# Twenty ring places instead of eighteen, the residual rows reloaded at the end, and the last group of the last expert between two tiles and three

## The diff under test

It has three parts. **(a)** `RS` is 20: the first 16 KB of `x1` become ring places 18 and 19 once `x1` is stored. SP waits at n = 18 for the store (`x1_stored`), for ACT's last reading (`xq_ready`) and PE's (`x1_T`). `FREE` becomes 541. **(b)** The residual tiles come back at the end: five loads `xf[t] <- x1_dram` of 512 KB each on ACT's queue, behind `gg_c`, at `w_used >= FREE + 6 + t//2` = 547 to 549. DVE waits for all five (`ld_xf >= 80`) between the two instructions of its first `finish`. **(c)** The order: `LAST` is 0, 1, 2, 3, context; ACT takes two squares, the last silu, three squares; DVE finishes two tiles, does `gated` and `turned` of the last group, finishes three tiles and copies the gains; POOL makes the first two roots before each half of its gathers. A few semaphores are shared (`ld_cache` into `ld_tab`, `silu_ready` into `zero_set`, `idx_ready` into `tab_set`).

```diff
-RS = 18
+RS = 20
-                   E0 + 26624, E0 + 34816, 90112, 32768, 122880, 114688)
+                   E0 + 26624, E0 + 34816, 90112, 32768, 122880, 114688,
+                   RING, RING + 8192)
-        Z = [RING_AT[(FREE - 1 + j) % RS] for j in range(6)]
+        Z = [RING_AT[(FREE - 1 + j) % RS] for j in range(9)]
+        xf = [at(f"xf{t}", Z[6 + t // 2] + t % 2 * 4096, [P, D]) for t in range(NT)]
-        LAST = [0, 1, NL, 2, 3]
+        LAST = [0, 1, 2, 3, NL]
@@ SP
+                if n == 18:
+                    sp.wait_ge(x1_stored, 16 * NT)
+                    sp.wait_ge(xq_ready, NT)
+                    sp.wait_ge(x1_T, NT)
@@ POOL
-            pool.wait_ge(idx_ready, 1)
+            pool.wait_ge(tab_set, 1)
+            def tile_rstd(i):
+                t = LAST[i]
+                pool.wait_ge(f_sq, i + 1)
+                rstd(rsx[:, t:t + 1], ssx[:, t:t + 1], D, EPS).then_inc(f_rs, 1)
+            tile_rstd(0)
             rows_of(ysum_dram[:, :].rearrange("t (n d) -> (t n) d", n=2), zfA, zfB)
+            tile_rstd(1)
             pool.wait_ge(x1_stored, 16 * NT)
             rows_of(x1_dram[:, :], zxA, zxB)
-            for i, t in enumerate(LAST):
-                pool.wait_ge(f_sq, i + 1)
-                rstd(rsx[:, t:t + 1], ssx[:, t:t + 1], D, EPS).then_inc(f_rs, 1)
+            for i in range(2, NT):
+                tile_rstd(i)
@@ ACT
-            for i in range(NT):
+            for t in LAST:
+                act.wait_ge(w_used, FREE + 6 + t // 2)
+                src = x1_dram[2 * t * P:2 * (t + 1) * P, :].rearrange("(p n) d -> p (n d)", n=2)
+                act.dma_start(xf[t][:, :], src).then_inc(ld_xf, 16)
+            for i in range(2):
                 tokens_square(i)
             silu(last, 2)
+            for i in range(2, NT):
+                tokens_square(i)
@@ DVE
-                dve.tensor_tensor(fin[t][:, :], fin[t][:, :], x1[:, home(t), :], ALU.add).then_inc(f_ready, 1)
+                if i == 0:
+                    dve.wait_ge(ld_xf, 16 * NT)
+                dve.tensor_tensor(fin[t][:, :], fin[t][:, :], xf[t][:, :], ALU.add).then_inc(f_ready, 1)
-            for i in range(NT):
+            for i in range(2):
+                finish(i)
+            gated(last, 2)
+            turned(last, 2)
+            for i in range(2, NT):
                 finish(i)
             dve.wait_ge(w_used, FREE + 5)
             half_rows(zgA, gg_l, 64)
             half_rows(zgB, gg_c, 32)
-            gated(last, 2)
-            turned(last, 2)
```

More of the change, by code:

```diff
@@ L332, in program @@
         SH1, SC1, GT1, SH2, SC2, GT2 = (KD * i for i in range(NMOD))
-        ld_par, ld_tab, ld_cache, ld_dft, ld_wo = (
-            sem(n) for n in ("ld_par", "ld_tab", "ld_cache", "ld_dft", "ld_wo"))
+        ld_par, ld_tab, ld_dft, ld_wo = (
+            sem(n) for n in ("ld_par", "ld_tab", "ld_dft", "ld_wo"))
         ld_x = [sem(f"ld_x{t}") for t in range(NT)]
@@ L345, in program @@
             sem(n) for n in ("hh_ready", "hl_ready", "in_hi_ready", "in_lo_ready", "high_ready", "low_ready"))
-        silu_ready = sem("silu_ready")
         x_sq, xn_ready = sem("x_sq"), sem("xn_ready")
@@ L370, in program @@
         wr_ready, shift_done = sem("wr_ready"), sem("shift_done")
-        idx_ready = sem("idx_ready")
         w_used = sem("w_used")
@@ L384, in program @@
         f_sq, f_ready, out_stored, prompt_stored = (sem(n) for n in ("f_sq", "f_ready", "out_stored", "prompt_stored"))
-        ctx_summed = sem("ctx_summed")
+        ctx_summed, ld_xf = sem("ctx_summed"), sem("ld_xf")
         x1_stored, gg_set, gg_stored, gg_loaded = (sem(n) for n in ("x1_stored", "gg_set", "gg_stored", "gg_loaded"))
@@ L622, in _ @@
             slab_multiplied(sp, "mod", N_M1 - 1)
-            sp.dma_start(kT[:, :, 0:P], a["ck"]).then_inc(ld_cache, 16)
+            sp.dma_start(kT[:, :, 0:P], a["ck"]).then_inc(ld_tab, 16)
             sp.dma_start(w_r[:, :, :].rearrange("p k e -> p (k e)"), a["w_r"]).then_inc(ld_dft, 16)
@@ L631, in _ @@
             slab_multiplied(sp, "mod", NMB - 2)
-            sp.dma_start(vr[:, 0, :], a["cv"]).then_inc(ld_cache, 16)
+            sp.dma_start(vr[:, 0, :], a["cv"]).then_inc(ld_tab, 16)
             def attention_weights(m):
@@ L899, in mod_T @@
                 last.then_inc(mod_done, 1)
-            pe.wait_ge(silu_ready, 1)
+            pe.wait_ge(zero_set, 5)
             for i in range(N_M1):
@@ L977, in _ @@
                     mod_rows(i)
-            pe.wait_ge(ld_cache, 32)
+            pe.wait_ge(ld_tab, 64)
             pe.wait_ge(ld_dft, 64)
@@ L1352, in _ @@
             act.activation(sil_w[:, :, 0:2].rearrange("p k c -> p c k"),
-                           pT[:, C_COL:C_COL + 16].rearrange("p (c k) -> p c k", c=2), ACT.Silu).then_inc(silu_ready, 1)
+                           pT[:, C_COL:C_COL + 16].rearrange("p (c k) -> p c k", c=2), ACT.Silu).then_inc(zero_set, 1)
             for t in TILES:
@@ L2093, in _ @@
             dve.tensor_copy(idx_g[2][:, :], ps[:, 3, 2 * E_:2 * E_ + 1]).then_inc(idxg_set, 1)
-            dve.tensor_copy(idxT[:, 2, :], ps[:, 3, 2 * E_:3 * E_]).then_inc(idx_ready, 1)
+            dve.tensor_copy(idxT[:, 2, :], ps[:, 3, 2 * E_:3 * E_])
             dve.wait_ge(tabT_done, 3)
```

## The program it belongs to

```python
x = x + gt1 * rmsnorm(y, g_post_mix)              # "x1" in the kernel: the residual rows
h = rmsnorm(x, g_pre_ffn) * (1 + sc2) + sh2
y = expert_choice_ffn(h, w_router, w_gate, w_up, w_down)
x = x + gt2 * rmsnorm(y, g_post_ffn)              # the output

def expert_choice_ffn(h, ...):                    # once for context, once for latents
    aff = softmax(xt @ w_router)
    g, idx = lax.top_k(aff.T, cap)                # 16 experts, 64 latent and 16 context rows each
    xe = xt[idx]
    hid = silu(xe @ w_gate) * (xe @ w_up)         # width 2816
    ye = (hid @ w_down) * g[..., None]
    return zeros.at[idx].add(ye)
```

## Where the time went without the edit

| what | value |
|---|---|
| median of 3 runs | 1980.08 us (1978.12 to 1980.7) |
| profiled execution, its own time | 1978.42 us |
| its span | 1976.6 us |
| PE busy | 1911.9 us, 97% of the span |
| DVE, ACT, POOL busy | 459.7, 297.9, 138.8 us |
| DMA | 644.51 MB, mean 326 GB/s; 402 to 420 GB/s in each slice of the expert part but the first and the last |
| share of PE lines in the chain that ended last | 93% |

### Profiler output for the unedited kernel

How to read it: one execution, slowest core, us unless ns; L and a number is a source line. 1 busy time by engine, 2 the same in 40 slices (tenths; PEclk the granted TensorE clock), 3 DMA queues, 4 the chain that set the end, 5 groups by cost and what they waited for, 6 DMA issues and landing times.

```text
span 1976.6 us, 36677 instructions
## 1 busy us (share of the span) xinstructions
PE 1911.9 (97%) x16641; PEld 890.8 (45%) x16641; DVE 459.7 (23%) x814; ACT 297.9 (15%) x542; POOL 138.8 (7%) x214
## 2 busy tenths in 40 slices
PE   6999999999969999999999999999999999999995
PEld 2889787779853333333333333333333333333331
DVE  2432255557362101111011111101101010111104
ACT  4222244444220000000000000000000000000001
POOL 2000000000111101001010100101000010100002
PEclk9999999999979999999999999999999999999998
DMA  9751111112579999999999999999999999999993
GB/s 392 277 205 62 46 49 54 43 54 86 202 276 364 412 420 412 419 413 418 414 413 420 413 418 414 412 420 413 419 413 418 411 412 420 410 412 412 417 407 151
DMA packets 102164, 644.51 MB, mean 326 GB/s; under 512 B 11744, under 2 KB 15216, under 8 KB 44416
## 3 DMA queue, kind: packets, MB, share of 16 engines
q1 hardware_dynamic: 94544, 618.23, 76.4%
q0 software_dynamic: 6608, 20.85, 3.3%
q10 hardware_dynamic: 864, 3.15, 0.4%
HBM read 625.66 MB, written 16.52 MB: 325 GB/s over the span
## 4 chain that ended last, share of the span: by engine, by line
PE 93%; DMA 3%; DVE 2%; issue 1%; ACT 0%; SPq 0%; POOL 0%; POOLq 0%; DVEq 0%; ACTq 0%
PE ps L864 91%; DMA slab_x<-in_w_mod_blocks 1%; DMA gg_c<-gg_dram 1%; PE ps L1033 1%; DMA xe<-xn_dram,idx_g 0%; PE ps L952 0%; DVE topi L1998 0%; DVE topv L1997 0%; DVE work L2000 0%; PE ps L1170 0%; DVE Gs L1830 0%; PE ps L897 0%; DVE fin L2174 0%; PE ps L1063 0%; SPq L593 0%
## 5 line engine op out<-in xcount | busy, mean ns | idle before, releaser
L864 PE MATMUL ps<-ring,xeT 128*32 128x512 f32 (+1 forms) x9216 | 915.8, 558 | 0.6 <-DVE xeT L2053 0.6
L864 PEld LDWEIGHTS ps<-ring,xeT 128*32 128x32 f32 x9216 | 299.7, 110 | 610.4 <-issue 609.5
L864 PE MATMUL ps<-ring,hidT 128*32 128x512 f32 x4224 | 461.4, 594 | 9.6 <-DVE hidT L2137 9.6
L864 PEld LDWEIGHTS ps<-ring,hidT 128*32 128x32 f32 x4224 | 137.5, 110 | 324.2 <-issue 313.7
L2130 DVE TENSOR_TENSOR hid<-sil,ps 128x768 f32<-128x768 f32 (+1 forms) x48 | 42.6, 888 | 916.5 <-ACT sil L1634 916.4
L1634 ACT ACTIVATE sil<-ps 128x768 f32<-128x768 f32 (+1 forms) x48 | 36.3, 756 | 954.2 <-PE ps L864 954.2
L864 PE MATMUL ps<-hT_hi,gq_hi 128*128 128x320 f32 x256 | 88.2, 345 | 0.0
L864 PE MATMUL ps<-in_hi,hT_hi 128*128 128x384 f32 x240 | 82.3, 343 | 0.0
L864 PE MATMUL ps<-in_lo,hT_hi 128*128 128x384 f32 x240 | 80.4, 335 | 0.0
L864 PE MATMUL ps<-in_hi,hT_lo 128*128 128x384 f32 x240 | 80.3, 335 | 0.0
L864 PE MATMUL ps<-hT_hi,gq_lo 128*128 128x320 f32 x256 | 79.1, 309 | 0.0
(11 more groups left out here) (256 smaller groups left out, 1416.3 us busy)
## 6 DMA issues: line engine op xcount, KB each, us to landing
ring<-in_w_gu SPq DMA_DIRECT2D x256, 1024.0 KB, 24.3
ring<-in_w_dn SPq DMA_DIRECT2D x176, 1024.0 KB, 22.6
ring<-in_w_gu_rest SPq DMA_DIRECT2D x128, 768.0 KB, 23.2
slab_y<-in_w_mod_blocks SPq DMA_DIRECT2D x8, 2048.0 KB, 8.1
in_slab<-in_w_in_blocks SPq DMA_DIRECT2D x6, 1536.0 KB, 9.1
gq<-in_w_gates SPq DMA_DIRECT2D x16, 512.0 KB, 3.3
slab<-in_w_mod_blocks SPq DMA_DIRECT2D x3, 2048.0 KB, 16.5
x<-in_x_sample SPq DMA_DIRECT2D x8, 512.0 KB, 6.3
```

Source lines behind the costliest of these rows:

```text
L864: return pe.matmul(out, lhsT, rhs, start=first, stop=last, **kw)
```

## Measured

The kernel needs nearly the same time, 0.30% more.

| kernel | median us | ratio to before, 95% interval |
|---|---|---|
| before | 1979.51 (7 runs beside it) | |
| changed | 1985.74 (1983.35 to 1988.38, 7 runs) | 1.0030 [1.0019, 1.0041] |

The account below looks back on a forecast made before the run. PE bounds the loop, late DMA engines the end. Reloads in at 1950.0 (1946.5 - 3.5 + five at 1.4), plus 5.35 and 27.4, end the span at 1982.75, +6.1: 1986.2 us; range 1978 to 1993, the forecast's own 1984 to 1990.

Parts of the forecast that it names:

- What bounds the kernel: Expert loop: PE alone, no weight piece late; only the end can win, where late DMA engines hold hidT, 9.6 us.
- the lead: Ring loads from about 605 us: two more places put weight landings 3.5 us ahead, kept to the end.
- T: End of the kernel: time when all five reloads are in and DVE can go on, forecast 1950.0 us.
- p: ACT's queue at the end: price of each reload, taken as 1.4 us, between bounds of 1.25 and 4.33.
- rival 3: End of the kernel: the queue shares to the end, T = 1954 to 1959, +10 to +15 us, 1990 to 1995; chance 0.13.
- Part (c), from T on: DVE's end: PE starts down 2 at T + 5.35; behind hidT 27.4 us remain instead of 23.4, costing 4.0 more.
- Sum: Whole span: end = T + 32.75 = 1982.75 against 1976.6, +6.1 us; median forecast 1986.2 us.
- Reloads in time: End of the kernel: reloads there before needed, T under 1940, the 9.6 us stall goes, -11.8 us, 1968.3; chance 0.15.

Follow-up runs that it names:

- every kernel of the table: Before 1979.51 us; new order without reload 1969.18; changed with 18 places 1989.28; changed with one reload 1976.14; changed 1985.74; changed with ten reloads 1991.30.

## Review

### Why the prediction was right

- **What bounds the kernel.** Right: the loop is PE's and gained nothing from the deeper ring; all that changed is at the end.
- **Part (a), the lead.** 3.5 us taken, 2.8 measured by T with and without the two places. Right in kind, within its bounds of 2.7 and 5.0, and kept to the end as forecast. Near 610 us the sign is uneven: counted from the start of the loop, piece n = 18 lands 3.6 us earlier than before and n = 19 1.5, n = 60 2.5.
- **Part (b), T.** Forecast 1950.0; measured 1953.17 - 2.91 = 1950.3 on the clock of the kernel before. The step that carried it, 1946.5 - lead + 5p for the time when all work is done, fits every kernel of the table, with p = 1.3 us (1.4 taken) and a lead of 2.8 us (3.5 taken): 1946.5 - 2.8 + 6.5 = 1950.2. Both are read from these same profiles, one of each kernel, but three separate differences give the same p. The two misses, 0.7 us and 0.5 us, cancel but for 0.2; that part of the precision is luck, the mechanism is not. Two statements beside the sum were wrong. The last weight piece was to land at 1943.0 and landed later than before, not earlier, as SP's last loads show (issue ns, count, first and last start; then landing):

```profile
L699 SPq DMA_DIRECT2D ring<-in_w_dn x7: 1581/1662/5822, 1897.5 to 1911.8; - x7
...
DMA to landing us min/median/max: 28.0/34.0/39.8
```

  1911.8 + 39.8 = 1951.6, or 1948.7 on the old clock, against 1946.5: reloads and weights share to the end, 1.6 us short of T, and with one reload the same piece landed 3.8 us earlier (27.2 against 31.0). So the weights were not in by 1945 to 1947, which was also what spoke against rival 3. And ACT's queue never had the engines alone at 420 GB/s. `gg_c` was issued at 1918.31 and took 19.1 us to land: 1937.4, or 1934.5 on the old clock, not 1937. My bounds for p, 1.25 and 4.33, held.
- **Part (c), from T on.** `turned` ends at 1958.33, T + 5.16; PE starts at T + 5.21 against 5.35 forecast. From the end of `turned` to the end of the span it is 27.7 us against 27.4. The 0.3 is POOL's first context scatter, which took 1.35 us instead of 0.96; the second scatter and the second root stand behind it on the chain in both kernels. Before and changed:

```profile
1963.48 0.96 POOL L853 DMA_INDIRECT out<-yrB,idx_oB  x1 [1.62 <-DVE yrB L2212]
1972.52 1.35 POOL L863 DMA_INDIRECT out<-yrB,idx_oB  x1 [1.62 <-DVE yrB L2232]
```

  The other kernels with the new order on DVE and reloads have 1.35 us too, the old order with reloads 0.96; why is open.
- **Sum.** T + 32.83 against T + 32.75.
- **The rivals.** Reloads in time would have given 1968.3; the order without any reload, which is that case, gave 1969.18. Two things stand for the missing 1 us there and cannot be told apart: PE's wait of 1.4 us for weights, and the store of the context tile, landed at 1945.01 + 8.25 = 1953.26. POOL's scatter started at 1953.55, and after the context join it could have started at 1953.46 at the earliest, so either alone would have held it. By the Trainium skill's fixed formula for the gpsimd path ("DMA: Bandwidth & Descriptors", the anatomy of one DMA) a reload would take an estimated 3.2 us; the trace does not agree. With waits of its own the first was used 1941.83 - 1924.59 = 17.2 us after its issue:

```profile
1924.59 4.14 ACTq L1696 DMA_DIRECT2D xf<-x_dram  x5
```

**What stays open.** Why only part of the DMA engines is late near the end. In the changed kernel the share is again below 1 while both queues have work (0.76, 298 GB/s):

```profile
1933.00:1945.00 12.00, 12.00 (x128) 3.90 (x120) 0.00 (x0) 3.99 (x7) 7.86 (x14) 1.00 0.76 298
```

That some engines are late and hold every landing up was my reading of such rows. The sum made from it fits six kernels, and the 176 GB/s of one queue alone fit it; but the trace does not name the engine of a packet, and no run took the lateness away.

### What to carry to other kernels

Where a buffer is freed by storing its rows and loading them back, price the load where it lands, at the end of a queue that shares with the main stream, and look at what stands behind its wait on that engine; here the reload cost 20 us (1989.28 against 1969.18) to win a lead of 3. Do not wait for five transfers where one is needed. When you price a transfer by the difference of two runs, look whether the same transfer ends last in both. And try the reordering without the resource change that came with it: here the order alone gave 10 to 11 us, and the reload hid it. When a stall goes and the time stays, the stalled engine was not the path.

### What the hardware showed that I had not expected

Issuing a DMA took 5 to 18 times as long late in the loop as at its start. SP's issues in the changed kernel take 328 ns early and 1581 to 5822 ns for the last seven (above), where the time to landing has grown from a median of 15.0 to 34.0 us:

```profile
L699 SPq DMA_DIRECT2D ring<-in_w_dn x7: 328/328/328, 618.3 to 632.9; - x7
```

In the kernel with ten reloads the same happened to ACT:

```profile
L1700 ACTq DMA_DIRECT2D xg<-x_dram x5: 326/445/3253, 1928.2 to 1932.6; - x5
```

The last of them held ACT for 3.25 us, and its squares started only at 1935.9. That the backlog of the queue makes the issue slow is my reading; no run tested it. On ACT such an issue delayed the compute behind it; here T hid that.
